# Expert up halves on a queue issued by GpSimd, in a mixer and mixture-of-experts kernel

## What was changed

Of chunks 0 to 3, SyncE now issues the gate transfer alone, for experts 1 to 31. GpSimd issues the up transfer on the same `w_used[c]`, in its own loop, and it counts on semaphores of its own, `up_loaded[c]`. TensorE waits on both semaphores before it reads such a chunk. Expert 0, and the additional blocks for experts with over 64 tokens, stay with SyncE whole.

```diff
+LOOPED = (E - 1) // QUAD
+        up_loaded = [sem(f"up_loaded{c}") for c in range(4)]
 # SyncE
-            looped = (E - 1) // QUAD
-            with sp.Fori(0, looped) as q:
+            def load_first(e, c):
+                dst, src = chunk_parts(e, c)[0]
+                sp.dma_start(dst, src).then_inc(w_loaded[CHUNK_SLOT[c]], 16)
+
+            with sp.Fori(0, LOOPED) as q:
                 for i in range(1, QUAD + 1):
                     for c in range(CHUNKS):
                         sp.wait_ge(w_used[c], q * QUAD + i)
-                        load_chunk(bass.ds(q * QUAD + i, 1), c, w_loaded[CHUNK_SLOT[c]])
-            for e in range(looped * QUAD + 1, E):
+                        load_first(bass.ds(q * QUAD + i, 1), c)
+            for e in range(LOOPED * QUAD + 1, E):
                 for c in range(CHUNKS):
                     sp.wait_ge(w_used[c], e)
-                    load_chunk(e, c, w_loaded[CHUNK_SLOT[c]])
+                    load_first(e, c)
 # GpSimd, after its last memset
+            def load_second(e, c):
+                dst, src = chunk_parts(e, c)[1]
+                pool.dma_start(dst, src).then_inc(up_loaded[c], 16)
+
+            with pool.Fori(0, LOOPED) as q:
+                for i in range(1, QUAD + 1):
+                    for c in range(4):
+                        pool.wait_ge(w_used[c], q * QUAD + i)
+                        load_second(bass.ds(q * QUAD + i, 1), c)
+            for e in range(LOOPED * QUAD + 1, E):
+                for c in range(4):
+                    pool.wait_ge(w_used[c], e)
+                    load_second(e, c)
 # TensorE
             def chunk_here(q, i, c):
-                pe.wait_ge(w_loaded[CHUNK_SLOT[c]],
-                           q * (QUAD * CHUNK_INC[c]) + ((i + 1) * CHUNK_INC[c] + slot_total[CHUNK_SLOT[c]]))
+                s, both = CHUNK_SLOT[c], CHUNK_INC[c]
+                pe.wait_ge(w_loaded[s], q * (QUAD * 16) + (both + 16 * i + slot_total[s]))
+                if c < 4 and not (isinstance(q, int) and i == 0):
+                    pe.wait_ge(up_loaded[c], q * (QUAD * 16) + 16 * i)
```

## What the kernel has to compute

```python
# gate, up: (32, 2048, 512); down: (32, 512, 2048)
def block_fn(args):
    tok, wt, e = args
    xb = x2[tok]
    hb = jax.nn.silu(xb @ w_gate[e]) * (xb @ w_up[e])
    return (hb @ w_down[e]) * wt[:, None].astype(xb.dtype)
```

## Baseline

| what | value |
|---|---|
| median of 3 runs | 1619.0 us |
| the profiled execution: its time, its span | 1624.11 us, 1622.1 us |
| TensorE busy in the span | 1527.5 us (94%) |
| bytes moved by DMA, mean rate over the span | 492.38 MB, 304 GB/s |
| queue of SyncE (q1): bytes, share of 16 engines | 489.12 MB, 77.2% |
| GpSimd busy in the span | 15.5 us |

### Its profile

The page is one execution under the profiler, slowest core; times in us unless marked ns, Lnnn a source line. Parts: engine busy times, 40 slices in busy tenths (PEclk is TensorE's granted clock), DMA queues, the critical chain, the costliest instruction groups (busy, mean ns, idle before and its releaser), DMA issues.

```text
span 1622.1 us, 16814 instructions
## 1 busy us (share of the span) xinstructions
PE 1527.5 (94%) x6798; PEld 779.0 (48%) x6798; DVE 363.9 (22%) x706; ACT 262.7 (16%) x508; POOL 15.5 (1%) x43
## 2 busy tenths in 40 slices
PE   5999999999899989999999999999999999999894
PEld 4888876776444553343343343343343343343341
DVE  2095410162631131101201201201201201101103
ACT  2002020144510111020020020020120110110011
POOL 1000000000000000000000000000000000000001
PEclk9999999999999989999999999999999999999975
DMA  9755354332426269999999999999999999999931
GB/s 280 212 156 179 121 168 154 109 88 66 106 79 207 114 239 382 422 421 421 421 422 422 422 422 422 422 422 422 422 421 422 421 422 422 422 422 421 422 151 52
DMA packets 134361, 492.38 MB, mean 304 GB/s; under 512 B 16588, under 2 KB 82352, under 8 KB 82864
## 3 DMA queue, kind: packets, MB, share of 16 engines
q1 hardware_dynamic: 127808, 489.12, 77.2%
q10 hardware_dynamic: 6512, 2.68, 0.7%
HBM read 489.67 MB, written 2.10 MB: 303 GB/s over the span
## 4 chain that ended last, share of the span: by engine, by line
PE 82%; DMA 11%; DVE 3%; ACT 2%; issue 1%; POOL 0%; DVEq 0%; SPq 0%; POOLq 0%; ACTq 0%
PE PS L912 24%; PE PS L708 13%; PE PS L928 11%; DMA ring<-in_expert_w_up_dram 10%; PE PS L903 7%; PE PS L806 7%; PE PS L935 6%; PE PS L699 3%; PE PS L729 3%; PE PS L1058 1%; PE PS L748 1%; PE PS L1030 1%; PE PS L781 1%; PE PS L918 1%; PE PS L763 0%
## 5 line engine op out<-in xcount | busy, mean ns | idle before, releaser
L912 PE MATMUL PS<-ring,XG 128*64 128x512 f32 x2112 | 471.4, 597 | 24.0 <-DMA ring<-in_expert_w_up_dram 18.4
L912 PEld LDWEIGHTS PS<-ring,XG 128*64 128x64 f32 x2112 | 146.5, 137 | 323.0 <-issue 276.6
L928 PE MATMUL PS<-ring,hTe 128*64 128x512 f32 x1056 | 233.9, 595 | 1.1 <-DVE hTe L1826 1.1
L1724 DVE TENSOR_TENSOR x<-PS,x 128x1024 f32<-128x1024 f32 x68 | 83.3, 1225 | 621.8 <-PE PS L935 621.8
L708 PE MATMUL PS<-hT,ring 128*128 128x256 f32 x768 | 167.0, 380 | 1.5 <-DVE hT L1434 1.5
L708 PEld LDWEIGHTS PS<-hT,ring 128*128 128x128 f32 x768 | 146.1, 191 | 22.1 <-DVE hT L1434 1.7
L928 PEld LDWEIGHTS PS<-ring,hTe 128*64 128x64 f32 x1056 | 72.9, 137 | 157.5 <-issue 154.4
L935 PE MATMUL PS<-Y,SW 128*128 128x512 f32 x272 | 133.8, 617 | 7.5 <-DVEq L1839 7.5
L903 PE MATMUL PS<-sel,xn 128*128 128x256 f32 x512 | 122.0, 392 | 0.8 <-DVE sel L1730 0.8
L903 PEld LDWEIGHTS PS<-sel,xn 128*128 128x128 f32 x512 | 96.8, 194 | 36.9 <-issue 23.5
L806 PE MATMUL PS<-ring,mix 128*128 128x512 f32 x256 | 113.1, 601 | 1.1 <-ACT mix L1187 1.1
(11 more groups left out here) (308 smaller groups left out, 748.5 us busy)
## 6 DMA issues: line engine op xcount, KB each, us to landing
ring<-in_expert_w_gate_dram SPq DMA_DIRECT2D x132, 1024.0 KB, 17.5
ring<-in_expert_w_up_dram SPq DMA_DIRECT2D x132, 1024.0 KB, 19.6
ring<-in_expert_w_down_dram SPq DMA_DIRECT2D x66, 2048.0 KB, 19.0
ring<-in_w_in_dram SPq DMA_DIRECT2D x22, 2048.0 KB, 8.8
ring<-in_w_out_dram SPq DMA_DIRECT2D x32, 256.0 KB, 6.9
ring<-in_w_out_dram SPq DMA_DIRECT2D x8, 1024.0 KB, 10.0
x<-in_x_dram SPq DMA_DIRECT2D x4, 1024.0 KB, 5.8
ring<-in_cmp_w_k_dram SPq DMA_DIRECT2D x1, 2048.0 KB, 9.5
```

Of the source, the lines that this page charges most:

```text
L912: mm = pe.matmul(PS[64 * u:64 * u + 64, 0, :], XG[:, 4 * c + j, i * SLOTS:(i + 1) * SLOTS], w[:, u, j, :], start=(c == 0 and j == 0), stop ...
L928: mm = pe.matmul(PS[64 * half:64 * half + 64, 2 + b, :], hTe[:, k, :], w[:, j, half * 1024 + b * 512:half * 1024 + (b + 1) * 512], start=( ...
L1724: dve.tensor_tensor(y, PS[:, 4 + 2 * cols:6 + 2 * cols, :].rearrange("p a b -> p (a b)"), y, ALU.add).then_inc(done, 1)
```

## A guess before measuring

The prediction took the DMA transfers, not their issue, to bound the kernel where the change acts. It added 0 for order, 0 for issue and 5 us for the second queue and uneven tail to 1619: 1624 us, range 1610 to 1660.

## Timing with the edit

Run time went up by 2.8%.

| what | before | after |
|---|---|---|
| median | 1617.83 us (4 runs) | 1664.01 us (4 runs) |
| ratio, 95% interval | | 1.0278 (1.0255 to 1.0301) |
| span of the profiled execution | 1622.1 us | 1662.0 us |
| TensorE busy | 1527.5 us | 1536.5 us |
| mean DMA rate, whole span | 304 GB/s | 296 GB/s |

The kernel got 46 us slower by the medians. The two profiled executions lie 39.9 us apart (1662.0 against 1622.1 us of span), as the profiled one of before, at 1624.1 us, is slower than most. On the chip of the first four experiments one run of the kernel before took 3227 us and one of the kernel with whole chunks in turn 4967 us; the ratios leave these two slow ones out.

The account below looks back on a forecast made before the run.

Parts of the forecast that it names:

- The transfers bound the expert part, and an earlier issue gains nothing: Expert loads, 640 to 1500 us: DMA share 1.01 at 421 to 422 GB/s, so issuing up halves earlier brings 0 us.
- Up halves overtake gate and down transfers if the queues share evenly: Landing of expert weights: with engines shared evenly, up halves land ahead of older gate and down transfers; counted as 0 us.
- Three overtaking halves delay the oldest chunk by about 7.5 us: Expert loads: three up halves at 2.5 us each land first, delaying the oldest chunk about 7.5 us and shifting TensorE's waits.
- At least 13 us of work remains queued even after the gathers, so the engines should not run dry: End of a quad's gathers: at least 13 us of queued transfers keep the DMA engines busy, so bytes end nearly unchanged.
- the sum: Whole kernel: 0 from the order, 0 from the issue, 5 us for second queue and uneven tail; 1619 + 5 = 1624 us.
- The way to the slow side: Expert transfers under two queues: engines a few per cent slower or lagging; 3% adds 28 us, about 1647 us; slower, chance 0.43.
- 0 from the order: Expert loads: the changed order of landing shifts TensorE's waits but adds 0 us to the kernel's time.

Follow-up runs that it names:

- the first four experiments: Changed kernel with up halves held: 1634.22 us; kernel before with whole chunks alternating queues: 1621.52; all expert loads on GpSimd's queue: 1635.81; that, block loads held: 1615.99.

## Afterwards

### Why the prediction was wrong

The prediction said 1624 us, no real change; measured were 1664.0 us against 1617.8 us. The main cause is the order in which the weights land in the ring of six buffers: the up halves, alone on GpSimd's queue, take half of the DMA engines and overtake older down chunks. TensorE then pauses at the down matmuls and frees its buffers late, and during the gathers, once in each quad of four experts, all weights for the free buffers have landed and the DMA engines run dry, 400 GB/s in the mean over 640 to 1500 us instead of 422. Three runs show it. With all weights of experts 1 to 31 on GpSimd's one queue, in the old order, and with SyncE's block loads held back until they had landed, the kernel took 1616.0 us; without that hold, 1635.8 us. With the change kept but the up halves issued later, once the older down chunks had landed, it took 1634.2 us instead of 1664.0 us.

- **The transfers bound the expert part, and an earlier issue gains nothing: right.** The engines were at 1.01 of share and 422 GB/s before (420 in the first stretch, which the prediction read as 421), and no kernel moved bytes faster over 640 to 1500 us, whichever queue carried them.
- **Up halves overtake gate and down transfers if the queues share evenly: right.** With work in both, they took 49.4% and 51.9% of the engines. The Trainium skill, DMA: Bandwidth & Descriptors, section "Queues, rings and completion order", says that each engine goes round-robin between the queues with work, packet by packet. The trace agrees in the shares: 400 packets of one queue against 401 of the other.
- **Three overtaking halves delay the oldest chunk by about 7.5 us: close.** In the quad looked at three up halves landed ahead of an older down chunk. That chunk took 28.2 us to land instead of 23.2 us, and TensorE waited 6.86 us for down, where it had waited 2.64 us for up halves.
- **"At least 13 us of work remains queued even after the gathers, so the engines should not run dry": this step failed.** The figure was the time to landing of the 1 MB gate halves issued at the end of the gathers (13.2 us in the median of two, 12.5 us for the later one), and it was read as spare work at the lowest point. Two things were missed. It holds the transfer's own time. And the queue goes on shrinking after the gathers, because no chunk is freed until down is used, 7.5 us later (in the kernel before, from 846.33 to 853.85 us): the 2 MB down chunk issued then landed in 12.4 us, of which its own bytes take 5 us at 422 GB/s. So about 7.4 us were left.

  The delay used them up. At the end of the first quad the changed kernel came to the gathers 9.2 us later than the kernel before (706.39 against 697.15 us), which is more than that, and the engines ran dry. It came again in each quad: in the fourth, 6.86 - 2.64 = 4.2 us more of wait and 2.8 us of slow matmuls, 7.0 us together, and a gate half issued in its gathers landed in 5.0 us, with nothing ahead of it. From quad to quad the kernel before took 119.3 us (935.69 to 1054.98 us, the start of the gathers), the time of four experts' weights at 422 GB/s, and the changed one 125.9 us (958.18 to 1084.09 us).

  With only two of the four up halves of an expert on GpSimd's queue 8.5 - 5.0 = 3.5 us were still left at the lowest point; that kernel waited 15.4 us for down in all, its engines did not run dry, and it took 1615.0 us.
- **The clock was left out of the sum.** After the pause of 6.1 us the granted clock was 0.50, 1.2 GHz, and 16 down matmuls took 6.43 us instead of 3.65 us. The down matmuls' busy time rose by 250.8 - 233.9 = 16.9 us in the whole kernel.
- **The way to the slow side was named with the wrong mechanism.** It was slower engines under two queues, 1647 us. The engines were not slower, but at times they had nothing to load.

The sum, from the two profiles: waits of the gate-up and down matmuls for weights 45.8 + 2.8 (the latter for gate halves) against 18.4 us, so 30.2 us more; 16.9 us more busy time in down; 4.4 us less in gate and up. That is 42.7 us, and the matmuls behind the last expert start 1579.21 - 1535.45 = 43.8 us later. The whole spans lie 39.9 us apart: some 4 us come back behind that point, where the same matmuls ran at a higher granted clock (16 of them, behind the down matmuls of the additional block, took 11.51 us instead of 13.88 us; the clock was 0.76 over 1604 to 1640 us, and before it was 0.71 over 1560 to 1600 us). The term "0 from the order" should have been some 40 us.

What stays open: with the up halves held until the older down chunks had landed, the kernel took 15 us more than the kernel before. Its waits for up halves were 34.1 us instead of 18.4 us, which accounts for the size, but whether the gap comes from the hold itself or from the start of the held transfers was not tried apart.

### What to carry to other kernels

Where DMA engines are full and a ring of buffers is small, one queue in the order of use is a schedule; a second queue with less work in it jumps ahead of the first, so split by whole chunks in turn (1621.5 us here) rather than by kind of weight (1664.0 us), if a split is wanted at all: one queue took 1616.0 us. To judge whether a pause of the consumer is free, look for the smallest amount of queued work over the whole period, after taking off the transfer's own time, and not at the time to landing at one point of it. An average at full use says nothing of how near to empty the queue comes.

### What the runs showed of the hardware

- GpSimd's queue, shown as software_dynamic, moved the same weights as fast as SyncE's: 422 GB/s and 101.3% of the engines over 860 us with 362.59 MB on it.
- In two stretches in which both queues had work the engines split evenly between them, 49.4% to 51.9%. The queue with less in it is thereby favoured; 12.6 MB of block loads beside the last expert cost 20 us (1635.8 against 1616.0 us).
- Issuing later can be faster: 1664.0 us against 1634.2 us with the up halves held back. The Trainium skill, DMA: Bandwidth & Descriptors, section "Issuing engines are not separate DMA queues", says that transfers of all issuing engines interleave on the same 16 DMA engines. The runs agree: no kernel moved more than 422 GB/s over 640 to 1500 us. They also show what the interleaving can cost.
- A pause of 6.1 us in dense matmuls was followed by a granted clock of 0.50 over the next 3.6 us; pauses of 1.3 us before the change left it at 1.00. With experts 1 to 31 on GpSimd's queue and no hold, a pause of 2.26 us was followed by 0.64 in the mean over the next 4.7 us.
